# A hybrid diffusion step: the modulation parts beside the FFN's up projection are summed by VectorE, and TensorE only adds over the partitions

## Chip, cores and metric

The kernel runs on one core of one Trainium2 chip. The metric is device time in microseconds (us); lower is better. TensorE is PE in the rows (PEld is its weight load), VectorE is DVE, ScalarE is ACT, GpSimd is POOL and SyncE, whose queue issues nearly all loads, is SP.

## Reference

One inference step sends 128 context tokens and 256 latent tokens through the same two layers (model width 1024, FFN width 2816). Each of the two streams has a conditioning vector, from which every layer makes six modulation vectors. Cut to what matters here:

```python
def _modulation(cond, w_ada, b_ada):
    m = jax.nn.silu(cond) @ w_ada + b_ada          # (1024,) @ (1024, 6144)
    return jnp.split(m[:, None, :], 6, axis=-1)

def _layer(x, cond, lp, ctx, rope):
    sh1, sc1, g1, sh2, sc2, g2 = _modulation(cond, lp['w_ada'], lp['b_ada'])
    h = _rmsnorm(x, lp['norm1_w']) * (1 + sc1) + sh1
    u = h @ lp['w_in']
    ...
    x = x + g1 * (mix @ lp['w_out'])
    h2 = _rmsnorm(x, lp['norm2_w']) * (1 + sc2) + sh2
    a, gt = jnp.split(h2 @ lp['ffn_w1'], 2, axis=-1)
    x = x + g2 * ((jax.nn.silu(a) * gt) @ lp['ffn_w2'])
```

## The kernel before

Activations lie transposed, features on the 128 partitions and all 384 tokens along the free axis. Every weight block comes from HBM in f32 into one of two `stage` buffers (SP, `load_w`), ACT rounds it to `whi` (`split_hi`, L948), DVE makes the rest `wlo = stage - whi` (`split_lo`, L1259), and PE multiplies three times (L465 to L467). `w_split` counts the blocks that DVE has split, `w_used` those that PE has finished.

**The up projection.** 22 tiles a layer, two to a pair; a tile is one 1 MB block and 48 matmuls of 386 columns into two PSUM banks. For each tile DVE waits for `w_used`, copies four columns (L1307), evacuates the banks times the RMS factor `nv` (L1677), splits the block of two tiles later, and makes the gated product (L1681); ACT rounds that to `hid_hi` (L984) and DVE subtracts for `hid_lo` (L1685). `load_up(i)` on SP loads the blocks of pair i; the load of tile n waits until the block of tile n-2 is split. The RMS factor of the stage, `rstd`, is finished by DVE (L1291) at about the end of tile 0 and counted in `rstd_ready`.

**The modulation.** One part is 1024 outputs of `w_ada` for both streams, loaded as eight blocks of 128 rows by 1024 columns (0.5 MB) into the four buffers of `adas`. Beside the up projection layer 0 makes three parts (the last FFN gate, and shift and scale of layer 1), layer 1 one. PE makes a part in eight `ada_block` calls, each with four small matmuls (L492; 32 weight columns, 256 moving columns, in four groups of array columns), four calls ahead of each tile of a pair. DVE copies the sum to `adac` (L1269), two transposes on PE turn it (`ada_turn`), and DVE adds the bias (`ada_mod`). On SP a part's eight loads stand behind the `load_up` of their pair, and a wait for `rstd_ready` ahead of them, because `adas` serves attention before. In layer 0 the parts stand at pairs 7 to 9 of 0 to 10, in layer 1 at pair 9.

**The down projection.** Two blocks of 0.69 MB for each of eight output tiles; its first half needs `hid_lo` of tiles 0 to 10, its second all 22. `upad` is the padded input of a convolution that ran before; POOL zeroes it during the FFN of layer 0 for the next layer.

Each engine runs its own instructions in the order of the program, and semaphores alone tie them. DMAs of SP stand in one queue.

Of the kernel before, what the change touches and what calls it, by code (L numbers as in the profile page):

```python
# [99 lines left out]
def program(nc, x_d, const_d, small_d, win_d, wdt_d, wout_d, wf1_d, wf2_d, wada0_d, wada_d, y_d, sssd_d, sret_d, ckv_d, kr_d):  # L100
    with ExitStack() as ctx:
# [162 lines left out]
            mix_b = sb("mix_b", [P, KW2 + 2, T], F32R, place)  # L264
        upad = sb("upad", [P, 6, PADT])
        dt_stage = nt[:, 1, 0:P]
        ps = ctx.enter_context(nc.psum_tensor("ps", [P, 8, 512], F32))


# [92 lines left out]
        eps = cc(K_EPS, 1)  # L362
        STATE_JOBS = ((0, 0), (0, 1), (1, 0), (2, 1))

        def slot(L, n):
            return (L * NB + n) % 2

# [10 lines left out]
        def _(sp):  # L378
# [23 lines left out]
            for L in range(DEPTH):  # L402
# [31 lines left out]
                def load_up(i):  # L434
                    for j in range(2):
                        load_w(L, FFN + j, wf1_d[L * N_F1 + i * 2 + j], BLK, i, 2)

                if L + 1 < DEPTH:
                    sp.wait_ge(fact2, L * 2 + 2)
                    sp.dma_start(small[:], small_d[L + 1]).then_inc(small_in, 16)  # L440
                with sp.Fori(1, L * 2 + (N_F1 // 2 - 4)) as i:
                    load_up(i)
                for t in range(3 - 2 * L):
                    load_up(t + L * 2 + N_F1 // 2 - 4)
                    sp.wait_ge(rstd_ready, L * RSTD + 7)
                    for k in range(KD):
                        load_ada(t + L * 6 + 5, k)
                load_up(N_F1 // 2 - 1)
                with sp.Fori(0, N_F2 // 2) as i:
                    for j in range(2):  # L450
                        load_w(L, DOWN + j, wf2_d[L * N_F2 + i * 2 + j], F2BLK, i, 2)
# [7 lines left out]
        def _(pe):  # L459
# [116 lines left out]
            for L in range(DEPTH):  # L576
# [325 lines left out]
                with pe.Fori(1, L * 2 + (N_F1 // 2 - 4)) as i:  # L902
                    for j in range(2):
                        ffn_up(i, j)
                for t in range(3 - 2 * L):
                    p, turn = t + L * 6 + 5, t + L * TURNS + 3
                    for j in range(2):
                        for k in range(4 * j, 4 * j + 4):
                            if k == 0:
                                pe.wait_ge(ada_out, turn)  # L910
                            ada_block(p, k)
                        ffn_up(t + L * 2 + N_F1 // 2 - 4, j)
                    pe.wait_ge(mod_ready, turn + 1)
                    ada_turn(turn, bank=5)
                for j in range(2):
                    ffn_up(N_F1 // 2 - 1, j)


                def ffn_down(i, m, first=False):
# [9 lines left out]

                pe.wait_ge(hid_lo_ready, L * KF + KH2)  # L930
                ffn_down(0, 0, True)
                ffn_down(0, 1)
                with pe.Fori(1, KD // 2) as i:
                    ffn_down(i, 0)
# [5 lines left out]
        def _(act):  # L940
# [72 lines left out]
            for L in range(DEPTH):  # L1013
# [214 lines left out]
                if L + 1 < DEPTH:  # L1228
                    act.wait_ge(fact1, 2)
                    act.wait_ge(w_used, L * NB + DOWN + 2)  # L1230
                    shifts_high(0)
                for t in range(KD):
                    for j in range(2):
                        if t < KD - 1:
                            split_hi(L, DOWN + 2 * t + j + 2, F2BLK)
                        elif L + 1 < DEPTH:
                            if j == 0:
                                split_dt(L + 1)
                            split_hi(L + 1, j)
                    down_square(t)  # L1240
            rstd(RSTD * DEPTH + 1, ps[:, 7:8, 0:T], 1, 1.0 / D)

# [2 lines left out]
        def _(dve):  # L1245
# [135 lines left out]
            for L in range(DEPTH):  # L1381
# [290 lines left out]
                def ffn_tile(i, j, width):  # L1672

                    t = (ny, nt)[j]
                    dve.wait_ge(w_used, L * NB + i * 2 + (FFN + j + 3))
                    shifted_from(j, 2 * j)
                    tt(t[:], ps[:, 2 * j:2 * j + 2, 0:T], over(nv[:, 0, :], 2), ALU.mult).then_inc(up_raw, 1)  # L1677
                    split_lo(L, FFN + j + 2, width, i, 2)
                    dve.wait_ge(silu_ready, L * N_F1 + i * 2 + (j + 1))
                    for st, t0, t1 in streams:  # L1680
                        last = stt(t[:, 1, t0:t1], t[:, 1, t0:t1], shifted[:, j, 1, st:st + 1], t[:, 0, t0:t1], ALU.add, ALU.mult)  # L1681
                    last.then_inc(hid_ready, 1)
                    dve.wait_ge(hid_hi_ready, L * N_F1 + i * 2 + (j + 1))
                    hk = bass.ds(i * 2 + j, 1)
# [3 lines left out]
                with dve.Fori(0, L * 2 + (N_F1 // 2 - 4)) as i:  # L1688
                    for j in range(2):
                        ffn_tile(i, j, BLK)  # L1690
                for t in range(3 - 2 * L):
                    i, p, turn = t + L * 2 + N_F1 // 2 - 4, t + L * 6 + 5, t + L * TURNS + 3
                    ffn_tile(i, 0, BLK)
                    ada_rows(p)
                    ffn_tile(i, 1, BLK)
                    ada_mod(turn, p, bank=5)
# [3 lines left out]
                if L + 1 < DEPTH:  # L1700

                    dve.wait_ge(mod_ready, (L + 1) * TURNS + 2)
                    nc.vector.tensor_copy(modl[:, 0:8, :], mod[:, base(L + 1, 0), :]).then_inc(fact1, 1)
                    stt(modl[:, 8:16, :], mod[:, base(L + 1, 8), :], 1.0, spread(cc(K_N1 + (L + 1) * KD, KD), 2, [P, KD]),
                        ALU.add, ALU.mult).then_inc(fact1, 1)
                for j in range(2):
                    ffn_tile(N_F1 // 2 - 1, j, F2BLK)

                for t in range(KD):
                    for j in range(2):  # L1710
                        if t < KD - 1:
                            split_lo(L, DOWN + 2 * t + j + 2, F2BLK)
                    if t == KD - 1 and L + 1 < DEPTH:
                        split_dt(L + 1)
                        split_lo(L + 1, 0)
                    dve.wait_ge(w_used, L * NB + DOWN + 2 * t + 1 + 3)
                    residual(L, t % 2, t, 40)
                    if L + 1 < DEPTH:
                        if t == 0:
                            dve.wait_ge(fact1, 2)  # L1720
                            shifts_low(0, 2 * L + 2)
                        scaled_low((L + 1) * 16 + t + 1, t, 8)
# [6 lines left out]
        def _(pool):  # L1729
# [11 lines left out]
            for L in range(DEPTH):  # L1741
# [75 lines left out]
                if L + 1 < DEPTH:  # L1817

                    pool.wait_ge(w_used, L * NB + FFN + 2)
                    g.memset(upad[:], 0.0).then_inc(pads_zeroed, 1)  # L1820
                for k in range(1, KD - 1):
                    pool.wait_ge(sq_ready, L * 16 + KD + k + 1)
# [133 lines left out]
```

## Time and profile before

| | |
|---|---|
| median of 3 runs | 1128.48 us (1128.31 to 1129.51) |
| the profiled execution | 1129.0 us, its span 1127.2 us |
| PE busy | 1042.8 us, 93% |
| DVE busy | 625.0 us, 55% |
| ACT busy | 441.6 us, 39% |
| PE's share of the chain that ended last | 79% |
| the 640 records of the modulation's small matmuls (L492) | 41.2 us |
| mean granted TensorE clock | 0.974 |

The span runs from the first to the last instruction; the 1.8 us between it and the execution's time lie around it. Shares of busy time are means over stages with different limits, so the two up projections (about 289 to 491 us and 831 to 1023 us) are read by themselves below.

### The profile page before, as it was taken

Reading aid. Unit: us, or ns where it says so; the run is one execution under the profiler, and the core shown is the slowest. Engines: PE = TensorE matmul, PEld = TensorE weight load, DVE = VectorE, ACT = ScalarE, POOL = GpSimd, SP = SyncE. Lnnn points to the kernel's source line nnn. Section 1 sums busy time; section 2 is a strip of 40 time slices with the busy share of each in tenths; the row PEclk is TensorE's granted clock in tenths of the full one; section 3 lists DMA queues with packets and bytes.
Section 4 is the critical chain, followed back from the end, with each engine's and each line's share of the span. In section 5 each row is a group of like instructions: output and inputs, shape, how many; then the busy total and the mean of one; then the engine's idle time right before and its main releaser. Section 6 shows DMA issues by size and latency. Waiting matters only on the chain.

```text
span 1127.2 us, 16387 instructions
## 1 busy us (share of the span) xinstructions
PE 1042.8 (93%) x6528; PEld 948.5 (84%) x6528; DVE 625.0 (55%) x1102; ACT 441.6 (39%) x684; POOL 124.3 (11%) x139
## 2 busy tenths in 40 slices
PE   3969997989999999999998998788999999999996
PEld 2658896478899999999997888646889999999995
DVE  3664577756655544444447556776575555544333
ACT  3135436425433333333334643643463333323221
POOL 0030524001200000000003042400020000000010
PEclk9988999989999999999999999998999999999998
DMA  9461225503333368433364222460123333453331
GB/s 387 181 252 68 85 78 222 194 1 119 112 112 122 138 253 308 176 106 126 128 238 164 75 85 75 167 250 3 45 105 132 129 112 126 172 201 103 129 128 56
DMA packets 30678, 159.56 MB, mean 142 GB/s; under 512 B 3424, under 2 KB 4384, under 8 KB 19872
## 3 DMA queue, kind: packets, MB, share of 16 engines
q1 hardware_dynamic: 29328, 149.63, 36.5%
q10 hardware_dynamic: 1296, 9.18, 1.9%
q8 instruction: 38, 0.62, 0.2%
q14 instruction: 16, 0.13, 0.0%
HBM read 156.27 MB, written 2.52 MB: 141 GB/s over the span
## 4 chain that ended last, share of the span: by engine, by line
PE 79%; DVE 10%; ACT 5%; issue 3%; POOL 2%; DMA 1%; DVEq 0%; SPq 0%; ACTq 0%; POOLq 0%
PE ps L465 23%; PE ps L467 22%; PE ps L466 22%; PE ps L492 2%; ACT whi L948 1%; DVE wlo L1259 1%; PE ps L847 1%; PE ps L769 1%; PE ps L829 1%; DVE v L1406 1%; ACT u L1046 1%; DMA const<-const_dram 1%; PE ps L550 1%; PE ps L645 1%; PE ps L541 1%
## 5 line engine op out<-in xcount | busy, mean ns | idle before, releaser
L465 PE MATMUL ps<-h_hi,whi 128*128 128x386 f32 (+1 forms) x1120 | 387.6, 346 | 5.8 <-issue 4.8
L467 PE MATMUL ps<-h_hi,wlo 128*128 128x386 f32 (+1 forms) x1120 | 382.0, 341 | 0.0
L466 PE MATMUL ps<-h_lo,whi 128*128 128x386 f32 (+1 forms) x1120 | 381.4, 341 | 0.0
L1259 DVE TENSOR_TENSOR wlo<-stage,whi 128x2048 fp32r<-128x2048 f32 (+1 forms) x106 | 223.7, 2110 | 164.8 <-ACT whi L948 164.8
L948 ACT ACTIVATE whi<-stage 128x2048 fp32r<-128x2048 f32 (+1 forms) x106 | 185.8, 1752 | 241.7 <-PE ps L467 217.8
L465 PEld LDWEIGHTS ps<-h_hi,whi 128*128 128x128 f32 x1120 | 213.5, 191 | 17.7 <-issue 14.4
L466 PEld LDWEIGHTS ps<-h_lo,whi 128*128 128x128 f32 x1120 | 213.6, 191 | 0.3
L467 PEld LDWEIGHTS ps<-h_hi,wlo 128*128 128x128 f32 x1120 | 212.7, 190 | 0.1
L465 PE MATMUL ps<-hid_hi,whi 128*128 128x384 f32 x352 | 118.3, 336 | 0.0
L466 PE MATMUL ps<-hid_lo,whi 128*128 128x384 f32 x352 | 118.3, 336 | 0.0
L467 PE MATMUL ps<-hid_hi,wlo 128*128 128x384 f32 x352 | 118.3, 336 | 0.0
L1307 DVE COPY shifted<-ps 128x4 f32<-128x4 f32 x55 | 8.8, 160 | 105.9 <-PE ps L467 105.5
L465 PEld LDWEIGHTS ps<-hid_hi,whi 128*128 128x128 f32 x352 | 66.2, 188 | 0.0
L467 PEld LDWEIGHTS ps<-hid_hi,wlo 128*128 128x128 f32 x352 | 66.2, 188 | 0.0
L466 PEld LDWEIGHTS ps<-hid_lo,whi 128*128 128x128 f32 x352 | 66.2, 188 | 0.0
L1825 POOL TENSOR_TENSOR ny<-nv 128x384 f32<-128x384 f32 x2 | 2.2, 1093 | 447.4 <-ACT nv L1225 447.4
L1318 DVE SCALAR_TENSOR_TENSOR x<-ps,modl,x 128x128 f32<-128x128 f32 x96 | 35.4, 410 | 12.7 <-PE ps L467 12.7
L492 PE MATMUL ps<-adas,cond 128*32 128x256 f32 x640 | 41.2, 392 | 0.0
L1816 POOL TENSOR_TENSOR sq<-sq 128x384 f32<-128x384 f32 x12 | 16.6, 1386 | 179.3 <-ACT sq L965 179.3
L1181 ACT ACTIVATE adas<-ps,att 128x384 f32<-128x384 f32 (+1 forms) x24 | 12.2, 510 | 57.2 <-DVE att L1639 57.2
L492 PEld LDWEIGHTS ps<-adas,cond 128*32 128x32 f32 x640 | 18.4, 111 | 19.1 <-issue 9.9
L984 ACT ACTIVATE hid_hi<-nt 128x384 f32 (+1 forms) x22 | 11.6, 525 | 51.8 <-DVE nt L1681 51.8
(274 smaller groups left out, 1174.7 us busy)
## 6 DMA issues: line engine op xcount, KB each, us to landing
stage<-wf_dram SPq DMA_DIRECT2D x44, 1024.0 KB, 4.8
adas<-wada_dram SPq DMA_DIRECT2D x80, 512.0 KB, 5.6
stage<-win_dram SPq DMA_DIRECT2D x22, 1024.0 KB, 4.8
stage<-wf_dram SPq DMA_DIRECT2D x32, 704.0 KB, 4.1
stage<-wout_dram SPq DMA_DIRECT2D x8, 1024.0 KB, 5.7
adaf<-wada_dram ACTq DMA_DIRECT2D x6, 1024.0 KB, 15.5
small<-small_dram SPq DMA_DIRECT2D x2, 1202.5 KB, 9.3
adas<-wada_dram ACTq DMA_DIRECT2D x2, 1024.0 KB, 29.3
```

The lines of the kernel that those rows point to most:

```text
L465: mm(out, ah, bh, start=(k == 0), stop=False)
L466: mm(out, ah, bl, start=False, stop=False)
L467: return mm(out, al, bh, start=False, stop=(k == n - 1))
L492: last = mm(ps[j * CW:(j + 1) * CW, 4, half * 256:half * 256 + 256], cond[:, k, :], adas[:, b % 4, j * 256:(j + 1) * 256], start=(b == 0), ...
L541: last = mm(ps[:, 7, 0:T], ones, sq[:, k, :], start=(k == 0), stop=(k == KD - 1))
L550: last = mm(ps[j * CW:(j + 1) * CW, 4, half], cond[:, k, :], ada0[m][:, k, :], start=(k < 4), stop=(k >= 4))
L948: f(whi[:, g % 2, 0:width], stage[:, g % 2, 0:width], ACT.Copy).then_inc(w_hi, 1)
L984: f(hid_hi[:, bass.ds(i * 2 + j, 1), :], (ny, nt)[j][:, 1:2, :], ACT.Copy).then_inc(hid_hi_ready, 1)
L1181: f(pr[:, i % 2, 0:nk * P], ps[:, i % 2, 0:nk * P], ACT.Exp, bias=att[:, 1, i:i + 1], scale=SCALE, accum_out=att[:, 2, i:i + 1]).then_inc( ...
L1259: tt(wlo[:, g % 2, 0:width], stage[:, g % 2, 0:width], whi[:, g % 2, 0:width].bitcast(F32), ALU.subtract)\
L1318: last = stt(xm, ps[:, bank:bank + 1, t0:t1], gm, xm, ALU.mult, ALU.add)
L1816: g.tensor_tensor(sq[:, 0, :], sq[:, 0, :], sq[:, k, :], ALU.add).then_inc(sq_summed, 1)
```

## The change

DVE now makes the products of a part itself. For each of the eight loaded blocks it multiplies the 1024 columns by the block's 128 conditioning values, one a partition, once for each stream, and adds into `acc`, two rows of 1024 that lie in `upad` (`ada_add`: `ts` for block 0, `stt` for the other seven). What is left is a sum over partitions: `ada_sum` on PE takes 128 columns of `acc` as weights and two columns of ones as the moving operand, 16 times a part. DVE then adds the bias (`ada_sums_mod`).

A block's add stands in a tile between `split_lo` and the gated product. Blocks 0 and 1 of a part share a tile and each other block has its own: layer 0 fills tiles 0 to 6, 7 to 13 and 15 to 21, layer 1 tiles 0 to 6. PE's sums stand behind tiles 7 and 15 and, for layer 0's third part, behind the first output tile of the down projection. The shift of the next layer's normalisation on ACT and POOL's clearing of `upad` move behind that too. SP waits for `rstd_ready` once, ahead of the up loads from pair 1 on.

```diff
+        acc = upad[:].rearrange("p a t -> p (a t)")[:, 0:2 * D].rearrange("p (s n) -> p s n", s=2)
...
+        ADA_FROM = ((0, 7, 15), (0,))
+        def ada_tile(L, b):
+            return ADA_FROM[L][b // KD] + max(0, b % KD - 1)
+        def ada_loads(L, i):
+            return [divmod(b, KD) for b in range(KD * len(ADA_FROM[L])) if (0 if b < 4 else (ada_tile(L, b - 4) + 4) // 2) == i]
...
-                with sp.Fori(1, L * 2 + (N_F1 // 2 - 4)) as i:
-                    load_up(i)
-                for t in range(3 - 2 * L):
-                    load_up(t + L * 2 + N_F1 // 2 - 4)
-                    sp.wait_ge(rstd_ready, L * RSTD + 7)
-                    for k in range(KD):
-                        load_ada(t + L * 6 + 5, k)
-                load_up(N_F1 // 2 - 1)
+                sp.wait_ge(rstd_ready, L * RSTD + 7)
+                for i in range(N_F1 // 2):
+                    if i:
+                        load_up(i)
+                    for n, k in ada_loads(L, i):
+                        load_ada(L * 6 + 5 + n, k)
...
-                    for j in range(2):
-                        for k in range(4 * j, 4 * j + 4):
-                            if k == 0:
-                                pe.wait_ge(ada_out, turn)
-                            ada_block(p, k)
-                        ffn_up(t + L * 2 + N_F1 // 2 - 4, j)
+                def ada_sum(turn):
                     pe.wait_ge(mod_ready, turn + 1)
-                    ada_turn(turn, bank=5)
...
+                    pe.wait_ge(ada_out, turn + 1)
+                    for c in range(PART_TILES):
+                        for st in range(2):
+                            last = mm(ps[:, 5, 4 * c + 2 * st:4 * c + 2 * st + 2], acc[:, st, c * P:c * P + P], ones[:, 0:2],
+                                      start=True, stop=True)
+                    last.then_inc(ada_tr, 1)
...
+                up_pairs(1, 4)
+                ada_sum(L * TURNS + 3)
+                if L == 0:
+                    up_pairs(4, 8)
+                    ada_sum(4)
+                    up_pairs(8, N_F1 // 2)
+                else:
+                    up_pairs(4, N_F1 // 2)
...
                 ffn_down(0, 0, True)
+                if L == 0:
+                    ada_sum(5)
                 ffn_down(0, 1)
...
+                def ada_add(p, k):
+                    b = p * KD + k
+                    dve.wait_ge(ada_in[k % 4], p * 32 + 16 * (k // 4) - 48)
+                    dve.wait_ge(dve_step, steps[0])
+                    dve.wait_ge(ada_used, b + 4)
+                    for st in range(2):
+                        if k == 0:
+                            ins = ts(acc[:, st, :], adas[:, k % 4, :], cond[:, k, st:st + 1], None, ALU.mult)
+                        else:
+                            ins = stt(acc[:, st, :], adas[:, k % 4, :], cond[:, k, st:st + 1], acc[:, st, :],
+                                      ALU.mult, ALU.add)
...
                     split_lo(L, FFN + j + 2, width, i, 2)
+                    for p, k in beside:
+                        ada_add(p, k)
                     dve.wait_ge(silu_ready, L * N_F1 + i * 2 + (j + 1))
...
                     pool.wait_ge(w_used, L * NB + FFN + 2)
+                    pool.wait_ge(ada_tr, 6)
                     g.memset(upad[:], 0.0).then_inc(pads_zeroed, 1)
```

SP, layer 0, from the first two blocks of the up projection (`stage<-wf_dram`) on. `small` is the next layer's small constants. Before:

```order
L390 DMA stage<-wf_dram 128x2048 [waits w_split] x2
L440 DMA small<-small_dram 128x2405 [waits fact2]
L441 UNCONDITIONAL_BRANCH
L441 ISA
L390 ISA [waits w_split]
L390 DMA stage<-wf_dram 128x2048
```

And now:

```order
L402 DMA stage<-wf_dram 128x2048 [waits w_split] x2
L452 DMA small<-small_dram 128x2405 [waits fact2]
L396 DMA adas<-wada_dram 128x1024 [waits ada_used,rstd_ready]
L396 DMA adas<-wada_dram 128x1024 [waits ada_used] x3
L402 DMA stage<-wf_dram 128x2048 [waits w_split] x4
L396 DMA adas<-wada_dram 128x1024 [waits ada_used] x3
```

The loads of tiles 2 and 3, which followed the constants directly, now stand behind a wait for `rstd_ready` and four loads of modulation rows.

DVE, layer 0, tile 0 of the up projection. Before:

```order
L1307 COPY shifted<-ps 128x4 [waits w_used]
L1677 TENSOR_TENSOR ny<-ps,nv 128x768
L1259 TENSOR_TENSOR wlo<-stage,whi 128x2048 [waits w_hi]
L1679 REGISTER_ALU
L1681 SCALAR_TENSOR_TENSOR ny<-ny,shifted 128x128 [waits silu_ready]
```

And now:

```order
L1326 COPY shifted<-ps 128x4 [waits w_used,rstd_ready]
L1725 TENSOR_TENSOR ny<-ps,nv 128x768
L1278 TENSOR_TENSOR wlo<-stage,whi 128x2048 [waits w_hi]
L1699 TENSOR_SCALAR upad<-adas,cond 128x1024 [waits ada_used,dve_step,ada_in0]
L1699 TENSOR_SCALAR upad<-adas,cond 128x1024
L1701 SCALAR_TENSOR_TENSOR upad<-adas,cond,upad 128x1024 [waits ada_used,dve_step,ada_in1]
L1701 SCALAR_TENSOR_TENSOR upad<-adas,cond,upad 128x1024
L1731 SCALAR_TENSOR_TENSOR ny<-ny,shifted 128x128 [waits silu_ready]
```

Four adds (two blocks, two streams) stand between the split and the gated product; a tile with one block has two.

## Rows read from the trace of the kernel before

**Rows 1.** Busy time by windows: length, PE, PEld, DVE, ACT, POOL, granted clock, DMA

```profile
300.00:410.00 110.00, 110.00 (x623) 110.00 (x623) 60.74 (x82) 42.10 (x54) 0.00 (x0) 1.00 0.37 134
```

**Rows 2.** DVE in order of time, layer 0, after tiles 13 and 20: start, length

```profile
410.44 0.16 DVE L1307 COPY shifted<-ps 128x4 f32<-128x4 f32 x1 [2.14 <-PE ps L467]
...
482.93 0.16 DVE L1307 COPY shifted<-ps 128x4 f32<-128x4 f32 x1 [1.99 <-PE ps L467]
```

**Rows 3.** DVE in order of time, layer 1, after tiles 17 and 20

```profile
985.00 0.16 DVE L1307 COPY shifted<-ps 128x4 f32<-128x4 f32 x1 [2.14 <-PE ps L467]
...
1014.92 0.16 DVE L1307 COPY shifted<-ps 128x4 f32<-128x4 f32 x1 [2.28 <-PE ps L467]
```

**Rows 4.** PE in order of time, two-column matmuls of the first stage

```profile
52.03 0.50 PE L560 MATMUL ps<-const,adac 128*128 128x2 f32 x4
52.39 0.33 PE L465 MATMUL ps<-h_hi,dthi 128*16 128x384 f32 x1
```

**Rows 5.** PE's weight loads of the same four

```profile
51.86 0.58 PEld L560 LDWEIGHTS ps<-const,adac 128*128 128x128 f32 x4
```

**Rows 6.** DVE in order of time, tiles 0 and 1 of layer 0

```profile
301.32 0.56 DVE L1291 SCALAR_TENSOR_TENSOR nv<-nt,ny 128x384 f32<-128x384 f32 x1
...
303.37 2.29 DVE L1259 TENSOR_TENSOR wlo<-stage,whi 128x2048 fp32r<-128x2048 f32 x1 [0.23 <-ACT whi L948]
305.58 0.74 DVE L1681 SCALAR_TENSOR_TENSOR ny<-ny,shifted 128x128 f32<-128x128 f32 x2
...
308.52 0.16 DVE L1307 COPY shifted<-ps 128x4 f32<-128x4 f32 x1 [0.84 <-PE ps L467]
```

**Rows 7.** ACT in order of time, tile 0 of layer 0

```profile
301.41 1.92 ACT L948 ACTIVATE whi<-stage 128x2048 fp32r<-128x2048 f32 x1
...
306.45 0.53 ACT L984 ACTIVATE hid_hi<-ny 128x384 f32 x1 [2.43 <-DVE ny L1681]
```

**Rows 8.** SP in order of time: issue of the loads of tiles 2 and 4

```profile
288.48 0.35 SPq L390 DMA_DIRECT2D stage<-wf_dram  x1
...
305.83 0.33 SPq L390 DMA_DIRECT2D stage<-wf_dram  x1
```

**Rows 9.** SP in order of time: four loads of modulation rows

```profile
432.38 1.75 SPq L384 DMA_DIRECT2D adas<-wada_dram  x4
```

**Rows 10.** DMA issues from 434 (behind Rows 9) and from 288: us to landing

```profile
stage<-wf_dram SPq DMA_DIRECT2D x1, 1024.0 KB, 8.4
...
stage<-wf_dram SPq DMA_DIRECT2D x1, 1024.0 KB, 4.6
```

**Rows 11.** Busy time by windows, columns as in Rows 1

```profile
75.70:85.90 10.20, 0.27 (x2) 0.03 (x1) 6.69 (x9) 2.67 (x3) 9.11 (x19) 0.62 0.51 183
85.90:91.80 5.90, 5.89 (x63) 5.29 (x64) 0.07 (x1) 1.30 (x5) 0.00 (x0) 0.50 0.10 43
...
289.80:293.20 3.40, 3.40 (x13) 3.40 (x11) 1.90 (x3) 2.21 (x2) 1.37 (x1) 0.50 0.70 287
```

**Rows 12.** DVE in order of time, tiles 0 and 1 of layer 1

```profile
841.92 0.56 DVE L1291 SCALAR_TENSOR_TENSOR nv<-nt,ny 128x384 f32<-128x384 f32 x1
...
849.11 0.16 DVE L1307 COPY shifted<-ps 128x4 f32<-128x4 f32 x1 [0.83 <-PE ps L467]
```

**Rows 13.** DVE's groups by line and shape: busy us, mean ns of one, idle before

```profile
L1259 DVE TENSOR_TENSOR wlo<-stage,whi 128x2048 fp32r<-128x2048 f32 x74 | 171.6, 2320 | 69.9 <-ACT whi L948 69.9
...
L1646 DVE TENSOR_SCALAR adas<-adas,att 128x384 f32<-128x384 f32 x16 | 6.7, 421 | 0.6
...
L1725 DVE SCALAR_TENSOR_TENSOR sq<-x,const,nv 128x384 f32<-128x384 f32 x8 | 4.3, 609 | 0.0
...
L1576 DVE TENSOR_TENSOR u<-u,v 128x1024 f32<-128x1024 f32 x2 | 3.3, 1656 | 0.0
```

**Rows 14.** DVE in order of time, last product of layer 0's up projection

```profile
495.72 0.56 DVE L1685 TENSOR_TENSOR hid_lo<-nt,hid_hi 128x384 fp32r<-128x384 f32 x1 [0.59 <-ACT hid_hi L984]
```

**Rows 15.** PE in order of time, second half of the first down tile

```profile
496.95 0.34 PE L465 MATMUL ps<-hid_hi,whi 128*128 128x384 f32 x1
```

More of the change, by code:

```diff
@@ L901, in _, with up_pairs @@
                 ffn_up(0, 1)
-                with pe.Fori(1, L * 2 + (N_F1 // 2 - 4)) as i:
-                    for j in range(2):
[L904 to L907, printed above, removed]
-                        for k in range(4 * j, 4 * j + 4):
-                            if k == 0:
-                                pe.wait_ge(ada_out, turn)
-                            ada_block(p, k)
-                        ffn_up(t + L * 2 + N_F1 // 2 - 4, j)
-                    pe.wait_ge(mod_ready, turn + 1)
-                    ada_turn(turn, bank=5)
-                for j in range(2):
-                    ffn_up(N_F1 // 2 - 1, j)
+                def ada_sum(turn):
+                    pe.wait_ge(mod_ready, turn + 1)
+                    pe.wait_ge(ada_out, turn + 1)
[4 more added lines that the diff above has]
+                    last.then_inc(ada_tr, 1)
+                def up_pairs(first, end):
+                    with pe.Fori(first, end) as i:
+                        for j in range(2):
+                            ffn_up(i, j)
+                up_pairs(1, 4)
[6 more added lines that the diff above has]
+                    up_pairs(4, N_F1 // 2)
                 def ffn_down(i, m, first=False):
@@ L1227, in _ @@
                 use_exp_and_ln()
[L1228 to L1231, printed above, removed]
                 for t in range(KD):
@@ L1239, in _ @@
                             split_hi(L + 1, j)
+                    if t == 0 and L + 1 < DEPTH:
+                        act.wait_ge(fact1, 2)
+                        shifts_high(0)
                     down_square(t)
@@ L1670, in _, with ada_sums_mod, ffn_tile @@
                 rstd(L * RSTD + 6, ps[:, 7:8, 0:T], 1, 1.0 / D)
-                def ffn_tile(i, j, width):
+                def ada_add(p, k):
[9 more added lines that the diff above has]
+                                      ALU.mult, ALU.add)
+                        if st == 0:
+                            steps[0] += 1
+                            ins.then_inc(dve_step, 1)
+                    ins.then_inc(ada_used, 1)
+                    if k == KD - 1:
+                        dve.wait_ge(dve_step, steps[0])
+                        dve.wait_ge(ada_used, b + 5)
+                        dve.sem_inc(ada_out, 1)
+                def ada_sums_mod(turn, p):
+                    dve.wait_ge(ada_tr, turn + 1)
+                    t0 = p * PART_TILES
+                    tt(mod[:, t0:t0 + PART_TILES, :], ps[:, 5, 0:4 * PART_TILES].rearrange("p (c s w) -> p c s w", c=PART_TILES, s=2)[:, :, :, 0],
+                       const[:, K_BADA + t0:K_BADA + t0 + PART_TILES].unsqueeze(2).to_broadcast([P, PART_TILES, 2]), ALU.add)\
+                        .then_inc(mod_ready, 1)
+                def ffn_tile(i, j, width, beside=()):
                     t = (ny, nt)[j]
@@ L1686, in ffn_tile @@
                         .then_inc(hid_lo_ready, 1)
[L1688 to L1696, printed above, removed]
+                for tile in range(N_F1):
+                    for n, first in enumerate(ADA_FROM[L]):
+                        if tile == first + 7 + n and n < 2:
+                            ada_sums_mod(L * TURNS + 3 + n, L * 6 + 5 + n)
+                    beside = [(L * 6 + 5 + b // KD, b % KD) for b in range(KD * len(ADA_FROM[L])) if ada_tile(L, b) == tile]
+                    ffn_tile(tile // 2, tile % 2, BLK if tile < N_F1 - 2 else F2BLK, beside)
                 dve.wait_ge(mod_ready, L * TURNS + 5)
@@ L1699, in _ @@
                 dve.wait_ge(gate2_ready, L + 1)
[L1700 to L1707, printed above, removed]
                 for t in range(KD):
@@ L1719, in _ @@
                         if t == 0:
+                            ada_sums_mod(5, 7)
+                            dve.wait_ge(mod_ready, (L + 1) * TURNS + 2)
+                            nc.vector.tensor_copy(modl[:, 0:8, :], mod[:, base(L + 1, 0), :]).then_inc(fact1, 1)
+                            stt(modl[:, 8:16, :], mod[:, base(L + 1, 8), :], 1.0, spread(cc(K_N1 + (L + 1) * KD, KD), 2, [P, KD]),
+                                ALU.add, ALU.mult).then_inc(fact1, 1)
                             dve.wait_ge(fact1, 2)
```

## The prediction

> **What bounds the kernel now.** I read the busy time by windows first. From 300 to 410 us, in layer 0's up projection before any modulation part, PE is busy all 110 us at the full granted clock, DVE for 60.74, ACT for 42.10, POOL not at all [rows 1]. The reader should see that in this stage a microsecond taken from PE is a microsecond of the kernel, and that DVE has almost half its time to give, as long as nothing PE waits for comes late. Next, DVE in order of time: its first copy of a tile marks the end of that tile on PE. Tile 1 ends at 308.52 [rows 6] and tile 13 at 410.44 [rows 2]: 101.92 us for 12 tiles, 8.49 a tile. The third view, SP's issues, says how early a tile's block is loaded: tile 2's was issued at 288.48 and landed 4.6 us later, at 293.1 [rows 8, 10], but ACT takes it only at 301.41 [rows 7]. This load is 8.3 us ahead of its need.
>
> **What the change saves on PE.** In layer 0 tiles 14 to 20 end between 410.44 and 482.93 [rows 2]: 72.49 us, where seven plain tiles take 59.43. The three parts therefore cost 13.1 us, their small matmuls, transposes and changes of pace together. In layer 1 three tiles take 985.00 to 1014.92 [rows 3], 29.92 against 25.47: 4.4 us for one part. Saved: 17.5 us.
>
> **What it adds on PE.** Four times 16 matmuls of a 128x128 f32 block of weights with two moving columns. The first stage has this form: the trace holds two records for each matmul there, so a sum is 32 records. Four records took 0.36 us from the first to the next other matmul, 52.03 to 52.39, 0.09 each [rows 4]; their four weight loads span 0.58 us, at most 0.145 each [rows 5]. The 0.58 holds the whole length of the last load, so the price lies nearer the lower end: I take 0.11. A sum is then 3.5 us and the four are 14.2 (11.5 to 18.6). PE's bare exchange gains only 3.3 us.
>
> The Trainium skill, page "TensorE: Matmul & The Clock Gate", section "LDWEIGHTS (loading the stationary operand)", speaks against such an exchange: a load's time goes by the weight's columns, P/1.2 ns, however little is streamed behind it. By it 128 columns are 107 ns, an estimate of 13.7 us for the four sums against my 14.2; the rows' bounds of 90 and 145 ns hold it.
>
> **What it adds on DVE.** No row has a two-input operation of 128x1024 in SBUF without company. Between 609 ns for 384 columns (L1725) and 2320 for 2048 (L1259) [rows 13] a straight line gives 1.27 us at 1024: 2.5 for a block's two streams. Block 0 uses a one-input operation, 421 against 609 ns at 384 columns [rows 13]; I scale it to 1.7 for the two. The upper bound is the one row of 128x1024, L1576 with 1656 ns [rows 13], 3.3 a block; the lower is 1.7.
>
> Does DVE still keep pace? When it runs behind PE, a tile's loop goes through ACT: 1.96 from the start of ACT's rounding to DVE's split (301.41 to 303.37), 2.21 from there to the next DVE operation (305.58), the adds, and 1.40 from the gated product to the end of ACT's `hid_hi` (305.58 to 306.98) [rows 6, 7]. Without adds that is 5.6 us, with one block 8.1, below PE's 8.49. So DVE pays with idle time, and catches up 0.4 us a tile when it is late. After a sum it starts its tile 3.5 us late with two blocks to add; the split that PE needs next stands ahead of these adds and has a whole PE tile of cover, so I cost that at nothing.
>
> **What moves on SP, and it is the largest term.** The loads of tiles 2 and 3 now stand behind the wait for `rstd_ready` and four loads of modulation rows. In layer 0 `nv` is finished at 301.88 [rows 6], which is what the wait waits for. SP issues 0.17 us after a release: DVE's split ends at 303.37 + 2.29 = 305.66 and SP's next issue is at 305.83 [rows 6, 8]. So the four loads start at 302.05. The nearest case is at 432.38, where four such loads took 1.75 us to issue and a weight block issued behind them landed 8.4 later [rows 9, 10], 10.2 after the first issue. Tile 2's block then lands at 312.2, rounding and splitting take the 4.25 us from 301.41 to 305.66, and PE can start tile 2 at 316.6. It is free at 308.5: an idle 8.1 us.
>
> Two things follow. DVE stood in the split of tile 2 meanwhile, and the split of tile 3 waits for its adds of blocks 0 and 1 (1.7 + 2.5), the 1.40, and 4.25 for the next block: 316.5 + 9.8 = 326.3, when PE at full clock ends tile 2 at 325.1. And the clock: after a stretch in which PE was busy 0.27 of 10.2 us, it ran 5.9 us at half clock, and another spell of half clock lasted 3.4 [rows 11]. At half clock a stretch does half its work, so 1.7 to 2.9 us go; tile 2 ends near 327, which covers the late split. Tile 3 before started at 308.5 + 8.5 = 317.0, so the start costs 10.0 us (9.3 without the half clock, 11.0 with its longest). Later tiles don't give it back, since PE has no idle time there. Layer 1 has the same code, and its `nv` and tile 1 stand 540.6 us behind layer 0's, both [rows 6, 12]: again 10.0. Together 20.0.
>
> **The end of layer 0's up projection.** Tile 21 now carries a block. Its `hid_lo` was ready at 496.28 [rows 14], and PE came for it at 496.95 [rows 15], 0.67 us of cover. With 2.5 us more PE waits 1.9 (0.2 to 2.6 by the block's bounds). Layer 1 has no add there. The third sum's bias, the shift and the first scaled tile, later on DVE and ACT, lie beside the next down tile on PE, which takes 11 us; POOL's clearing of 2 us comes long before the next layer.
>
> **Sum.** 17.5 saved, less 14.2 for the sums, 20.0 for the two starts, 1.9 at the end: 18.6 us slower. The profiled execution's 1129.0 (span 1127.2 and 1.8 around it) becomes 1147.6; the median lies 0.5 lower, so 1147.1. A change below 0.2% (2.3 us) could hardly be told from none.
>
> **Rivals.**
> 1. *The block is not held up by the four loads ahead of it.* It would land 4.6 us after its own issue, at 308.4; PE starts tile 2 at 312.7, and with the half clock and the late split tile 3 begins 5.5 us late, 11 in both layers: 17.5 - 14.2 - 11 - 1.9, 9.6 slower, 1138. For it: one queue, but 16 engines. Against it: 8.4 us instead of 4.6 in that very place [rows 10]. The Trainium skill's page "DMA: Bandwidth & Descriptors", section "Queues, rings and completion order", says that completion within one issuing engine's queue need not follow the order of issue. By that rule this rival can happen; the 8.4 us show that the engines served the rows first. 1 in 10.
> 2. *DVE becomes the bound.* At 3.3 us a block the loop is 8.9, above 8.49: 0.4 us in each of some 25 tiles with an add, and where a part's last add stands right ahead of a sum PE waits some 3.5 more, once in each layer. 10 + 7 more, 1164. For it stands L1576 alone; against it the line through two larger groups. Decides above 2.9 a block. 6 in 100.
> 3. *Not slower: the start is covered.* If tile 2's block were split before PE asks for it, only 17.5 - 14.2 - 1.9 is left: 1.4 us faster, 1127.1, no change. Its place is SP's queue at 302, its price the 20 us above; to come out within 0.2% the starts may cost 3.7 together, 1.8 each, which needs tile 2's block landed by 306. A load issued at 302 with an idle queue lands at 306.6, and it has 2 MB ahead of it. 4 in 100.
>
> **How the numbers follow.** The forecast has 80 in 100. Its own range: sums 2.7 down to 4.4 up, starts 1.4 down to 2 up, the end 1.7 down to 0.7 up; not all at once, 1142 to 1153. With rival 1 the range reaches down to 1137; rivals 2 and 3 stay outside. Slower by over 0.2%: forecast and rivals 1 and 2, 0.96. Rival 3 is 0.03 no change and 0.01 faster, with cheaper sums.
>
> **What would show it.** Tile 2's block issued after 303.7 in layer 0 instead of 288.5, landing near 312; an idle PE of about 8 us after tile 1 in both layers, released by DVE's split; a half clock behind it; 3.5 us between tiles 7 and 8, and between 15 and 16; adds of 1.2 to 1.3 us on DVE with tiles still 8.49 apart; a PE wait of 2 us inside layer 0's first down tile. I am wrong if tile 2 starts without a gap, if the sums take under 2.5 us or over 5, or if the tiles with an add run over 8.6 us apart.

## The result, and the profile after

| | before | after |
|---|---|---|
| median, range, of 4 runs each on one chip | 1128.83 us (1128.31 to 1129.51) | 1155.11 us (1151.29 to 1162.48) |
| ratio, 95% interval | | 1.024 (1.0188 to 1.0293) |
| the profiled execution, its span | 1129.0, 1127.2 us | 1162.5, 1160.6 us |
| PE busy; DVE busy | 1042.8; 625.0 us | 1057.7; 697.0 us |
| mean granted clock of the profiled execution | 0.974 | 0.956 |

The kernel became slower, as forecast, but by more: 1155.1 lies above the range of 1137 to 1153. The executions of the changed kernel now differ by 11 us, those of before by 1.2; the longer an execution, the lower its mean granted clock (0.966, 0.965, 0.963, 0.956). The profiled one is the longest of the four. That spread is the first hint of what the forecast left out.

**The starts.** First SP, then the DMA issues, layer 0, changed kernel (start and length; in the second view KB and us to landing):

```profile
303.05 1.75 SPq L396 DMA_DIRECT2D adas<-wada_dram  x4
304.84 1.05 SPq L402 DMA_DIRECT2D stage<-wf_dram  x2
```

```profile
stage<-wf_dram SPq DMA_DIRECT2D x1, 1024.0 KB, 9.8
```

Tile 2's block is issued at 304.84, where before it was at 288.48 [rows 8], and lands 9.8 us later, 11.6 after the first of the four loads ahead of it (the forecast: 10.2). ACT, DVE and PE follow, each in order of time, with the idle time before a row and what ended it in brackets:

```profile
314.63 1.91 ACT L968 ACTIVATE whi<-stage 128x2048 fp32r<-128x2048 f32 x1 [12.09 <-DMA stage<-wf_dram]
```

```profile
316.57 2.29 DVE L1278 TENSOR_TENSOR wlo<-stage,whi 128x2048 fp32r<-128x2048 f32 x1 [12.49 <-ACT whi L968]
318.78 1.41 DVE L1699 TENSOR_SCALAR upad<-adas,cond 128x1024 f32<-128x1024 f32 x2
320.32 2.48 DVE L1701 SCALAR_TENSOR_TENSOR upad<-adas,cond,upad 128x1024 f32<-128x1024 f32 x2
```

```profile
309.29 0.33 PE L477 MATMUL ps<-h_hi,wlo 128*128 128x386 f32 x1
318.92 0.69 PE L475 MATMUL ps<-h_hi,whi 128*128 128x386 f32 x1 [9.30 <-DVE wlo L1278]
```

The chain reads from load to PE without a break: 314.63, 316.57, 318.92. PE stands idle between tiles 1 and 2 for 9.3 us. PE's largest group names the price over the whole kernel: DVE's split, which cost it 1.0 us of idle time before (first view), costs it 18.5 now (second view).

```profile
L465 PE MATMUL ps<-h_hi,whi 128*128 128x386 f32 (+1 forms) x1120 | 387.6, 346 | 5.8 <-issue 4.8 <-DVE wlo L1259 1.0
```

```profile
L475 PE MATMUL ps<-h_hi,whi 128*128 128x386 f32 (+1 forms) x1120 | 391.5, 350 | 23.4 <-DVE wlo L1278 18.5 <-issue 4.8
```

**The sums.** PE at the first and the second sum of layer 0:

```profile
372.75 3.63 PE L918 MATMUL ps<-const,upad 128*128 128x2 f32 x32
376.24 0.60 PE L475 MATMUL ps<-h_hi,whi 128*128 128x386 f32 x1
...
445.79 4.80 PE L918 MATMUL ps<-const,upad 128*128 128x2 f32 x32
450.45 0.67 PE L475 MATMUL ps<-h_hi,whi 128*128 128x386 f32 x1
```

The first takes 376.24 - 372.75 = 3.49 us from its start to PE's next matmul, the second 4.66. Now the busy time by windows, columns as in [rows 1]; behind POOL's pair stands the granted clock:

```profile
310.00:318.90 8.90, 0.00 (x0) 0.00 (x0) 2.33 (x2) 2.60 (x3) 0.00 (x0) 0.77 0.59 248
318.90:325.10 6.20, 6.18 (x19) 6.18 (x20) 5.38 (x9) 1.51 (x2) 0.00 (x0) 0.50 0.51 169
325.10:372.70 47.60, 47.60 (x270) 47.60 (x270) 40.18 (x46) 17.40 (x24) 0.00 (x0) 1.00 0.57 209
372.70:376.30 3.60, 3.60 (x35) 3.60 (x33) 0.56 (x1) 1.93 (x2) 0.00 (x0) 1.00 0.05 16
376.30:379.80 3.50, 3.50 (x12) 3.50 (x12) 3.38 (x5) 0.80 (x2) 0.00 (x0) 0.51 0.00 0
445.80:448.00 2.20, 2.20 (x22) 2.20 (x21) 0.00 (x0) 1.91 (x1) 0.00 (x0) 1.00 0.04 11
448.00:454.80 6.80, 6.80 (x27) 6.80 (x27) 4.17 (x6) 0.80 (x2) 0.00 (x0) 0.50 0.00 0
516.90:519.70 2.80, 2.80 (x27) 2.80 (x25) 1.05 (x1) 1.38 (x1) 0.00 (x0) 1.00 0.54 221
519.70:526.50 6.80, 6.80 (x25) 6.80 (x25) 4.29 (x9) 1.32 (x4) 2.06 (x1) 0.50 0.32 106
937.60:946.00 8.40, 8.40 (x50) 8.40 (x50) 4.52 (x7) 1.33 (x3) 0.00 (x0) 1.00 0.38 125
```

The half clock behind the idle start (0.50 from 318.9 to 325.1) was forecast. The others were not. Behind the first sum the clock is at half for 3.4 us, and it falls inside the second and the third for 6.8 us each, although PE's records fill these stretches (6.80 of 6.80). Behind layer 1's sum, which ends at 937.57, it stays at full. While the clock is full and blocks are added, PE is busy throughout: 47.60 of 47.60.

**Where the 33.4 us between the two spans are.** Each line is a difference of PE's times between the two profiles.

| us | part | forecast |
|---|---|---|
| -17.5 | the old parts (13.05 and 4.46) | -17.5 |
| +14.0 | four sums at 3.49 | +14.2 |
| +8.3 | half clock in and behind three sums: 1.61; 1.17 inside and 2.07 behind; 0.77 inside and 2.6 behind; 0.07 for the fourth | 0 |
| +22.4 | the two starts: 12.3 (9.4 idle, 2.9 half clock) and 10.05 (8.40 and 1.65) | +20.0 |
| +1.55 | half clock in layer 1's tile 0 | 0 |
| +2.0 | the end of layer 0's up projection | +1.9 |
| +1.2, +1.5 | the stages ahead of layer 0's and between the layers, in which the edit stands nowhere | 0 |

### The profile page after: what moved, and what is told of

Read it like the earlier page. It is cut to its first block, busy times and chain, and to the rows that moved or that the text cites. A ratio compares the mean times of both kernels' runs of the same rounds, so it can differ in the third digit from the quotient of the medians.

```text
span 1160.6 us, 15986 instructions
## 1 busy us (share of the span) xinstructions
PE 1057.7 (91%) x6392; PEld 969.6 (84%) x6392; DVE 697.0 (60%) x1158; ACT 440.9 (38%) x684; POOL 124.4 (11%) x139
## 4 chain that ended last, share of the span: by engine, by line
PE 76%; DVE 11%; ACT 5%; issue 3%; DMA 2%; POOL 2%; SPq 0%; DVEq 0%; ACTq 0%; POOLq 0%
PE ps L475 22%; PE ps L477 21%; PE ps L476 21%; ACT whi L968 2%; DMA stage<-wf_dram 2%; DVE wlo L1278 2%; PE ps L918 1%; PE ps L857 1%; PE ps L779 1%; PE ps L839 1%; ACT u L1066 1%; DMA const<-const_dram 1%; DVE v L1425 1%; PE ps L560 1%; PE ps L551 1%
## 5 line engine op out<-in xcount | busy, mean ns | idle before, releaser
L475 PE MATMUL ps<-h_hi,whi 128*128 128x386 f32 (+1 forms) x1120 | 391.5, 350 | 23.4 <-DVE wlo L1278 18.5
L475 PEld LDWEIGHTS ps<-h_hi,whi 128*128 128x128 f32 x1120 | 216.8, 194 | 32.5 <-DVE wlo L1278 18.2
L476 PEld LDWEIGHTS ps<-h_lo,whi 128*128 128x128 f32 x1120 | 217.1, 194 | 0.3
L477 PEld LDWEIGHTS ps<-h_hi,wlo 128*128 128x128 f32 x1120 | 215.5, 192 | 0.1
L1701 DVE SCALAR_TENSOR_TENSOR upad<-adas,cond,upad 128x1024 f32<-128x1024 f32 x56 | 69.3, 1280 | 0.5
L1004 ACT ACTIVATE hid_hi<-ny 128x384 f32 (+1 forms) x22 | 11.6, 525 | 88.8 <-DVE ny L1731 88.8
L1004 ACT ACTIVATE hid_hi<-nt 128x384 f32 (+1 forms) x22 | 11.6, 525 | 88.1 <-DVE nt L1731 88.1
L1201 ACT ACTIVATE adas<-ps,att 128x384 f32<-128x384 f32 (+1 forms) x24 | 12.3, 511 | 56.3 <-DVE att L1658 56.3
L1306 DVE TENSOR_SCALAR nv<-ps 128x384 f32<-128x384 f32 (+1 forms) x13 | 8.0, 617 | 37.2 <-ACT ny L980 37.2
```

The costliest lines, as they stand in the source:

```text
L475: mm(out, ah, bh, start=(k == 0), stop=False)
L476: mm(out, ah, bl, start=False, stop=False)
L477: return mm(out, al, bh, start=False, stop=(k == n - 1))
L1004: f(hid_hi[:, bass.ds(i * 2 + j, 1), :], (ny, nt)[j][:, 1:2, :], ACT.Copy).then_inc(hid_hi_ready, 1)
L1201: f(pr[:, i % 2, 0:nk * P], ps[:, i % 2, 0:nk * P], ACT.Exp, bias=att[:, 1, i:i + 1], scale=SCALE, accum_out=att[:, 2, i:i + 1]).then_inc( ...
L1701: ins = stt(acc[:, st, :], adas[:, k % 4, :], cond[:, k, st:st + 1], acc[:, st, :], ALU.mult, ALU.add)
```

## The experiments

All ratios are to the kernel before, run beside the kernel on the same chip. Its median there lies between 1129.2 and 1129.6 each time, so medians of different experiments are set side by side as well. They come in the order of the argument.

**The starts alone.** Does the queue order make them, and the wait or what stands ahead in the queue? First the changed kernel with the loads of tiles 2 and 3 back ahead of the wait:

```diff
-                sp.wait_ge(rstd_ready, L * RSTD + 7)
                 for i in range(N_F1 // 2):
                     if i:
                         load_up(i)
+                    if i == 1:
+                        sp.wait_ge(rstd_ready, L * RSTD + 7)
+                        for n, k in ada_loads(L, 0):
+                            load_ada(L * 6 + 5 + n, k)
-                    for n, k in ada_loads(L, i):
+                    for n, k in ada_loads(L, i) if i else ():
```

> The changed kernel with one thing moved: SP issues the blocks of tiles 2 and 3 before it waits for rstd_ready and loads the first four blocks of modulation rows. Theory (the start costs some 10 to 12 us a layer because tile 2's block is late): tile 2 follows tile 1 without a gap in both layers, no half clock there, and about 20 to 24 us go from 1155, to 1131 to 1135. Rival (the start is lost to DVE's adds in tiles 0 and 1 and not to SP's queue): the gap only moves to tile 3, and less than 8 us go.

Measured: 1140.29 us (1133.69 to 1140.84, 5 runs), 1.0094 (1.0077 to 1.0110). PE passes from tile 1 to tile 2 with no gap:

```profile
307.80 0.34 PE L480 MATMUL ps<-h_hi,wlo 128*128 128x386 f32 x1
307.97 0.34 PE L478 MATMUL ps<-h_hi,whi 128*128 128x386 f32 x1
```

So the place is right. The gain is 14.8 us from the changed kernel's 1155.11, short of the 20 to 24 expected, and 19.2 from the 1159.47 of its repeat further down. What is left is no wait between tiles 1 and 2. The profiled execution is the shortest (1133.69, clock 0.970; the other four 1138.9 to 1140.8 at 0.962 to 0.963). From tile 2 of layer 0 to that layer's end it has half clock only around the first output tile of the down projection. The first row is the wait for `hid_lo` there:

```profile
490.80:492.60 1.80, 0.02 (x1) 0.00 (x0) 1.21 (x4) 1.10 (x2) 0.00 (x0) 1.00 0.35 141
...
493.90:497.30 3.40, 3.40 (x13) 3.40 (x12) 1.62 (x1) 0.80 (x1) 0.00 (x0) 0.50 0.00 0
...
504.60:508.00 3.40, 3.40 (x14) 3.40 (x13) 2.22 (x5) 1.32 (x4) 1.27 (x1) 0.56 0.49 192
```

The half clock of the second row follows this wait of 1.8 us, that of the third row the third sum (500.06 to 503.55). Behind the other three sums of this execution the clock stays full.

Then the reverse: the kernel before, with only the wait and the first four modulation loads put ahead of `load_up(1)`, and with the wait alone there.

```diff
+                sp.wait_ge(rstd_ready, L * RSTD + 7)
+                for k in range(4):                      # left out where the wait stands alone
+                    load_ada(L * 6 + 5, k)
                 with sp.Fori(1, L * 2 + (N_F1 // 2 - 4)) as i:
                     load_up(i)
                 for t in range(3 - 2 * L):
                     load_up(t + L * 2 + N_F1 // 2 - 4)
-                    sp.wait_ge(rstd_ready, L * RSTD + 7)
-                    for k in range(KD):
+                    for k in range(0 if t else 4, KD):  # unchanged where the wait stands alone
                         load_ada(t + L * 6 + 5, k)
```

> The kernel before with only SP's new order at the start of the up projection: the wait for rstd_ready and the first four loads of modulation rows ahead of the blocks of tiles 2 and 3. TensorE still makes the products, VectorE adds nothing. Theory (the late block alone makes the start): tile 2 begins 8 to 10 us late in both layers, with half clock behind it, 18 to 24 us more, 1147 to 1153. Rival (half of the start comes from VectorE's adds): under 12 us more.

> The kernel before with the wait for rstd_ready alone ahead of tile 2's and 3's blocks, no rows loaded there. If the block then lands 4.6 us after an issue at 302, tile 2 can start at 311, 2.4 us late: 5 us in both layers, 8 with a half clock behind each, 1134 to 1137. The rest of the 18 to 24 us is then the 2 MB ahead of the block in the queue. Rival (the wait is what costs, the queue little): over 1142.

Measured: 1151.62 (1151.05 to 1153.70, 4 runs), 1.0204 (1.0189 to 1.0218), with the four loads; 1137.53 (1135.64 to 1138.29, 4 runs), 1.0070 (1.0056 to 1.0085), with the wait alone. PE at the start of tile 2, first with the loads, then without:

```profile
318.13 0.69 PE L467 MATMUL ps<-h_hi,whi 128*128 128x386 f32 x1 [8.89 <-DVE wlo L1261]
```

```profile
311.84 0.44 PE L465 MATMUL ps<-h_hi,whi 128*128 128x386 f32 x1 [2.87 <-DVE wlo L1259]
```

Against the 1129.4 of the kernel before the starts cost 22 us by themselves, their half clock included: the wait 8 of them, the 2 MB ahead in the queue the other 14. VectorE adds nothing in these two kernels, so its adds are not what makes the starts.

**The sums alone, on the kernel with the starts mended.** Two of the 16 matmuls only (this leaves out 14 of 16 of these parts' modulation values), and each sum done twice:

```diff
-                    for c in range(PART_TILES):
+                    for c in range(1):                                    # two of 16
+                    for c in [*range(PART_TILES), *range(PART_TILES)]:    # twice
```

> Tile 2's and 3's blocks first, and of the 16 matmuls of each sum only the first two, with two columns of ones; the other modulation values are whatever the bank held. It prices the sums together with the clock behind them. If a sum is 3.5 us and its half clock 0 to 3.4: 12 us for 14/16 of four sums and 5 to 9 us of clock less than with the same order of loads and whole sums, 1114 to 1119. If the half clock comes from something else than the sums, 12 us less and half clock at the same places.

> Tile 2's and 3's blocks first, as in the first experiment (1140.3), and each of the four sums done twice over, 32 two-column matmuls instead of 16; the result is the same. Theory (a sum costs 3.5 us, and the clock falls behind it because TensorE streams almost nothing meanwhile): half clock behind all four sums, and more than the bare 14.2 us, 1156 to 1163. Rival (the half clock is chance and has nothing to do with a sum's length): 14.2 us more and no more half clock than before, 1152 to 1155.

Measured: two of 16, 1119.79 (1118.13 to 1122.85, 4 runs), 0.9906 (0.9889 to 0.9922); twice, 1167.54 (1165.45 to 1169.28, 4 runs), 1.0335 (1.0320 to 1.0350). Both medians lie above what was expected, by 0.8 and 4.5 us. Against the 1140.29 of the single sums, 14/16 of four sums are worth 20.5 us, where 3.49 each makes 12.2, and a second pass costs 27.2 where 14.0 is its bare price. By these medians a sum costs nearly twice its own length. But the profiled execution of the single sums shows half clock behind only one of them, 1.7 us lost. So the rest of that price is argued and not shown, and a closer pair of kernels below gives much less. PE and windows of the first sum, done twice:

```profile
360.45 11.59 PE L921 MATMUL ps<-const,upad 128*128 128x2 f32 x64
371.90 0.67 PE L478 MATMUL ps<-h_hi,whi 128*128 128x386 f32 x1
```

```profile
360.40:362.70 2.30, 2.30 (x23) 2.30 (x22) 0.56 (x1) 1.92 (x2) 0.00 (x0) 1.00 0.06 14
362.70:371.90 9.20, 9.20 (x46) 9.20 (x45) 0.00 (x0) 0.00 (x0) 0.00 (x0) 0.50 0.00 0
371.90:376.30 4.40, 4.40 (x15) 4.40 (x16) 4.23 (x6) 0.80 (x2) 0.00 (x0) 0.50 0.00 0
```

The clock falls 2.3 us into the sum and is half for 13.6 us, again with PE busy throughout. All four sums of this execution show it (13.65, 13.65, 10.24 and 10.24 us at half). With two of 16 matmuls a sum takes 0.37 us (361.27 to 361.64), and no half clock follows any of the four. The stretch with the first two:

```profile
302.00:482.00 180.00, 180.00 (x1022) 180.00 (x1021) 147.99 (x180) 66.78 (x87) 0.00 (x0) 1.00 0.52 187
```

**Does the width of the moving operand matter?** 32 columns of ones instead of two, in the changed kernel, in a repeat of it beside the unaltered one, and with the starts mended (cut to the matmul; VectorE's read of the sums follows the new places):

```diff
-ps[:, 5, 4 * c + 2 * st:4 * c + 2 * st + 2], ..., ones[:, 0:2]
+ps[:, 5, 64 * c + 32 * st:64 * c + 32 * st + 32], ..., ones[:, 0:32]
```

> The changed kernel with 32 columns of ones behind each of the 16 weight blocks of a sum instead of two; the order of everything is the same. Theory (the clock falls behind a sum because TensorE streams almost nothing for 3.5 us): a sum still takes 3.5 us, since the weight load sets its pace, but no half clock follows it, and 5 to 8 us go, to 1147 to 1150, with less scatter between runs. Rival 1 (the half clock follows from the weight loads or from chance): the clock falls as before, 1151 to 1160. Rival 2 (32 columns lengthen a sum): sums of over 4.5 us, and nothing is gained.

> The changed kernel with 32 columns of ones in the sums. With tile 2's and 3's blocks first these columns were worth 7.7 us (1140.3 to 1132.5), in the changed kernel as it is nothing (1155.1 to 1156.1, over 4 executions each). If the columns keep the clock up whatever precedes: 4 to 8 us below the run beside it. If what they do depends on where a sum falls, as the second pair says: within 3 us of it.

> The changed kernel unaltered, beside the next run, so that the two can be compared over more executions: 1152 to 1160.

> Both edits: tile 2's and 3's blocks first, and 32 columns of ones in the sums. If both theories hold, what is left is 17.5 saved, 14.2 for four sums and 2 at the end of layer 0's up projection: 1127 to 1129, the time of the kernel before. If only the order of the loads matters: 1131 to 1137, with half clock behind the sums.

| | median (range, runs) | ratio (95%) |
|---|---|---|
| 32 columns | 1156.11 (1155.07 to 1159.62, 4) | 1.0239 (1.0218 to 1.0260) |
| again | 1157.39 (1153.78 to 1158.48, 5) | 1.0239 (1.0223 to 1.0255) |
| unaltered, beside it | 1159.47 (1157.67 to 1161.02, 5) | 1.0272 (1.0258 to 1.0286) |
| 32 columns, starts mended | 1132.55 (1130.67 to 1136.16, 10) | 1.0030 (1.0019 to 1.0042) |

The changed kernel with 32 columns still has half clock behind a sum (layer 1, PE and window):

```profile
926.33 3.75 PE L918 MATMUL ps<-const,upad 128*128 128x32 f32 x32
929.89 0.67 PE L475 MATMUL ps<-h_hi,whi 128*128 128x386 f32 x1
```

```profile
929.80:933.20 3.40, 3.40 (x12) 3.40 (x12) 3.08 (x4) 0.80 (x2) 0.00 (x0) 0.51 0.00 0
```

So wide columns don't keep the clock up reliably. In the changed kernel the 5 to 8 us expected of them did not come: they are worth nothing against its first median of 1155.11 and 2 us against the repeat. With the starts mended they are worth 7.7. Why so different is not settled.

The repeat of the unaltered kernel gives it a second profiled execution (1157.67 us, clock 0.962), with half clock in other places than the first. Behind sums 1, 3 and 4 it lasts 3.4 us each, behind the second there is none, and another 3.4 follow the wait for `hid_lo` in the first down tile (third row), where the first profile had none:

```profile
374.80:378.20 3.40, 3.40 (x13) 3.40 (x13) 2.75 (x4) 0.80 (x2) 0.00 (x0) 0.50 0.00 0
448.10:452.00 3.90, 3.90 (x24) 3.90 (x24) 3.71 (x5) 0.80 (x2) 0.00 (x0) 1.00 0.00 0
507.80:511.20 3.40, 3.40 (x13) 3.40 (x12) 1.63 (x1) 1.10 (x1) 0.00 (x0) 0.51 0.01 2
518.20:521.50 3.30, 3.30 (x12) 3.30 (x11) 2.45 (x6) 1.32 (x4) 1.86 (x1) 0.50 0.65 218
931.20:934.50 3.30, 3.30 (x12) 3.30 (x12) 3.07 (x4) 0.80 (x2) 0.00 (x0) 0.50 0.00 0
```

Over all profiled executions, the last two kernels of this table being described below:

| kernel | sums with half clock in or right behind them |
|---|---|
| changed kernel, two profiles | 1, 2 and 3; 1, 3 and 4 |
| 32 columns, two profiles | 3 and 4; 1, 3 and 4 |
| starts mended | 3 |
| starts mended, 32 columns | none |
| starts mended, two of 16 matmuls | none |
| starts mended, sums twice | all four |
| starts mended, tile 21 free | 3 |
| ones as the weights | none |

**The end of layer 0's up projection.** Starts mended, and the third part's blocks packed into tiles 15 to 20, so that tile 21 carries none:

```diff
-            return ADA_FROM[L][b // KD] + max(0, b % KD - 1)
+            k = b % KD
+            return ADA_FROM[L][b // KD] + (max(0, k - 2, k // 2) if b // KD == 2 else max(0, k - 1))
```

> Tile 2's and 3's blocks first (1140.3) and layer 0's third part packed into tiles 15 to 20, two blocks each in tiles 15 and 16, so that tile 21 carries no add. It prices the wait inside layer 0's first down tile: 2 us of waiting and about 1.5 us of half clock behind it, 1136 to 1138. If the half clock there comes from the third sum alone: 2 us, 1138 to 1139. If two blocks a tile make VectorE late: no gain.

Measured: 1130.99 (1129.50 to 1135.27, 11 runs), 1.0026 (1.0014 to 1.0038), 9.3 below the median with the starts mended alone, and 5 below what was expected. The two profiles differ by only 3.8: the wait of 2.0 and the 1.7 us lost to half clock behind it are gone, and the half clock behind the third sum is still there:

```profile
490.40:499.00 8.60, 8.60 (x61) 8.60 (x60) 2.83 (x2) 2.86 (x3) 0.00 (x0) 1.00 0.35 128
499.00:504.00 5.00, 5.00 (x24) 5.00 (x24) 3.91 (x9) 1.32 (x4) 2.06 (x1) 0.66 0.44 144
```

The other 5.5 us lie in executions that were not profiled, and go with the clock (0.970 to 0.972 in eight of the eleven, against 0.962 in most of the other kernel's).

**A version without these sums.** Starts mended, tail free, and the partition sum turned around: the ones are the weights (32 columns), `acc` moves, in eight matmuls of 256 columns over four groups of array columns, as the modulation's small matmuls do elsewhere; then DVE's copy and four transposes one pair later. Layer 0's third sum moves to the end of the up projection, and its transposes stand behind the first output tile of the down projection. The diff is cut to the sum:

```diff
-                    for c in range(PART_TILES):
-                        for st in range(2):
-                            last = mm(ps[:, 5, ...], acc[:, st, c * P:c * P + P], ones[:, 0:2],
-                                      start=True, stop=True)
+                    for st in range(2):
+                        for j in range(4):
+                            last = mm(ps[j * CW:(j + 1) * CW, 4, st * 256:st * 256 + 256], ones[:, 0:CW],
+                                      acc[:, st, j * 256:(j + 1) * 256], start=True, stop=True)
...
```

> Three edits: tile 2's and 3's blocks first; ones (32 columns) as the weights and acc as the moving operand, 8 matmuls of 256 columns in four groups of array columns, then a copy on VectorE and four transposes; and layer 0's third part packed into tiles 15 to 20, so that tile 21 carries no add. A sum should cost TensorE 0.9 us and its transposes 0.5 with 0.3 for the changes of pace, 6.8 for four parts against 17.5 saved: 1118. If the clock falls behind these sums as well: 1122 to 1126.

Measured: 1120.13 (1118.40 to 1123.85, 6 runs), 0.9928 (0.9913 to 0.9942): 0.7% faster than the kernel before, and faster than every kernel here that computes all of it. That lies between the two values expected. PE at the first sum, and one pair later at its transposes; then windows behind that sum and over most of layer 0's up projection:

```profile
359.43 1.07 PE L924 MATMUL ps<-upad,const 128*32 128x256 f32 x16
360.43 0.45 PE L481 MATMUL ps<-h_hi,whi 128*128 128x386 f32 x1
...
377.55 0.60 PE L516 MATMUL ps<-const,adac 128*128 128x128 f32 x4
```

```profile
360.50:369.10 8.60, 8.60 (x50) 8.60 (x50) 8.29 (x10) 1.84 (x3) 0.00 (x0) 1.00 0.38 148
302.00:482.00 180.00, 180.00 (x1045) 177.91 (x1048) 149.46 (x182) 64.56 (x85) 0.00 (x0) 1.00 0.51 187
```

The sum takes about 1 us, the transposes 0.4, the clock is at 1.00 over the whole stretch, and DVE carries 149 us of work in 180 without PE waiting.

This kernel and the one before it in this list (1130.99) differ in the form of the sums and in where the third one stands. Their medians lie 10.9 us apart. The lengths alone, four times 3.49 less 1.00 and 0.35, make 8.6. By this pair the clock costs 2.3 us for the four sums together, where the first profile of the changed kernel lost 8.3.

## Why the prediction was wrong, point by point

**Right: the sign and the mechanism of the starts.** Blocks issued late, landing behind 2 MB, PE idle until DVE's split (9.4 and 8.4 us for a forecast 8.1), half clock behind it, in both layers. The term was 20.0, at most 22.0; it measured 22.4 in the first profile, 23.3 in the second and 22 alone, so in both profiles its size lies just outside its own bound. The landing was 11.6 after the first issue in layer 0 and 10.5 in layer 1 for a forecast 10.2, and the half clock took 2.9 in layer 0, the upper bound.

**Right: the saving, the bare sums, the wait at the end, and DVE's pace.** 17.5 came out as computed. A bare sum took 3.49 us, 0.109 a record, where the forecast had 0.11 (14.1 for the four, written as 14.2). The Trainium skill, page "TensorE: Matmul & The Clock Gate", section "LDWEIGHTS (loading the stationary operand)", goes by the 128 columns alone, 107 ns; the runs agree. The wait of the first down tile was 2.0 for 1.9:

```profile
509.03 0.34 PE L477 MATMUL ps<-hid_hi,wlo 128*128 128x384 f32 x1
511.19 0.45 PE L475 MATMUL ps<-hid_hi,whi 128*128 128x384 f32 x1 [1.83 <-DVE hid_lo L1735]
```

What may follow that wait was missed. Eight profiled executions have it, and in six of them 3.4 us of half clock begin 1.0 to 1.5 us behind it, 1.7 us lost; the first profile of the changed kernel, shown here, is one of the other two.

DVE's two-input add took 1280 ns (1270 from the line between two groups), its group and two tile ends of the changed kernel:

```profile
L1701 DVE SCALAR_TENSOR_TENSOR upad<-adas,cond,upad 128x1024 f32<-128x1024 f32 x56 | 69.3, 1280 | 0.5
```

```profile
461.21 0.16 DVE L1326 COPY shifted<-ps 128x4 f32<-128x4 f32 x1 [1.43 <-PE ps L477]
...
495.22 0.15 DVE L1326 COPY shifted<-ps 128x4 f32<-128x4 f32 x1
```

Four tiles in 34.01 us, 8.50 each: DVE is not the bound (rival 2), the block was held up by the four loads (rival 1), and the start was not covered (rival 3).

**Failed: the term "four sums, 14.2", which costed a sum at its own length with nothing behind it.** The sums took 22.3 in the first profile: 14.0 as forecast and 8.3 of half clock. In the second they took 19.1, with 5.1 of half clock. The forecast looked for half clock only behind the two starts. Of the 14.8 us between the forecast difference of spans (18.6) and the measured one (33.4), 8.1 are this term, 2.4 the starts, 1.55 layer 1's tile 0, 0.1 the end and 2.7 stages without an edit. That execution is the longest of four; the median missed by 8.0. The second profile is nearer to it: its span lies 28.6 above that of the kernel before, 10.0 more than forecast, of which 4.9 are this term, 3.3 the starts and 1.8 the end of layer 0's up projection. The sums done twice, with half clock in all four and PE busy throughout, show that such sums bring the clock down, and the version with the ones as weights, that the work of the sum doesn't need it. The amount is not a constant of a sum: 8.3 and 5.1 us for four in the changed kernel, 1.7 in both profiles of single sums with the starts mended.

The range failed with it: the sums' bounds of 90 and 145 ns a record hold the bare price alone, and the four matmuls that gave them [rows 4] last half a microsecond, too short to show what follows a longer run of them.

**Open.** What in a sum brings the clock down; 32 moving columns instead of two did not settle it. Nor is it known why only some sums of an execution are followed by half clock, and others in the next execution, or why fewer of them are once the starts are mended; where a sum falls and what precedes it were not varied apart.

## What to carry to other kernels

A load that stands behind a wait and other loads pays twice, here 8 us for the wait and 14 for the bytes: mend the queue's order before judging the rest of an edit. Cost a run of small matmuls with what the clock does in and behind it, and see first whether the small operand can be the weights and the large one move. When executions of one kernel spread by 1% where they spread by 0.1% before, compare their mean granted clocks before looking for a wait.

## What the runs showed of the hardware

TensorE's granted clock fell to half while its records left no gap. The Trainium skill, page "TensorE: Matmul & The Clock Gate", section "Why this matters for your kernels", advises against idle gaps of TensorE, as they bring the half clock back. The starts agree with it (9.3 us idle, then 0.50); a shorter idle of 1.8 us was followed by 3.4 us at 0.50 in six of eight profiles. The sums show that a gap is not needed: 3.5 us of 128x128 f32 weight loads with two moving columns had 3.4 to 6.8 us at 0.50 in or behind them, at three of four sums in both profiles of the changed kernel and at one of four with the starts mended. Done twice, all four had 10.2 to 13.7 us. The same totals made with 32 weight columns and 256 moving columns, 1 us long, left it at 1.00 in the one execution profiled.
